# Chunk recurrence of a hybrid encoder step by VectorE scan instructions in a turning frame, with the next tile's attention and chunk rows moved between the second feed-forward products

## The chip, the cores and the metric

One Trainium2 chip, 8 cores, one program on all of them with different data. The metric is the device time in microseconds of the slowest core, the median of the runs. Cores do not exchange anything: each recomputes from the input what it needs of the frames before its own.

## The reference

One inference step of one layer over a prompt of 2 x 8192 frames of 1024 features and 16 short sample streams of 16 frames. What matters here:

```python
z = rmsnorm(x) @ w_in                      # 512 state space | 256 pooling | 256 memory queries
y_ssm = Re(C h) + D u,  h[t] = a*h[t-1] + B u[t]     # 32 groups x 16 channels, 64 complex states each
y_ssm = gelu(y_ssm); y_ssm *= sigmoid(y_ssm @ w_glu + b_glu)
y_pool = per-group linear of (trailing mean over 2/4/8/16 frames - frame)
y_mem  = 4-head attention of q into 256 memory tokens
merged = sum_b sigmoid(rmsnorm(x) @ w_gate + b_gate)_b * (branch_b @ w_br_b)
x += rmsnorm(merged @ w_out)
x += rmsnorm(((gelu(conv3(a)) * g) @ w_ffn_down))     # a, g = rmsnorm(x) @ w_ffn_up, 2 x 2816 wide
```

All data are float32 at the interface; the final states (state space, pooling, convolution) are outputs too.

## The kernel before, in words

Eight cores share two sequences: a core owns 2048 frames of one of them, plus 8 in front and two sample streams. Its frames are cut into four tiles of 520, 520, 528 and 520 columns (65, 65, 62+2+2 and 65 chunks of 8 frames; the third tile carries the two sample streams). Features lie on the 128 partitions, frames along the free dimension.

**Ahead of the tiles** (0 to about 290 us) twelve blocks of 512 earlier frames are reduced to one complex state per group (`prefix_block`, `block_sums`, `join_blocks`), GpSimd issues DMAs that copy the float32 weights in HBM to bfloat16 ones in HBM (`wbf<-wsrc`, 35 units in `CAST_ORDER`, called casts below), and the memory keys and values are made. SyncE then loads each weight unit from `wbf` into one of two rings of three buffers (`wA`, `wB`), in the order of `weight_uses`. A load waits for its own cast, and for the last use of the buffer that it overwrites. SyncE's queue is in order, and it also loads `x` and stores `y`.

**A tile** goes through `front` (products with `w_in`, pooling, attention, chunk rows), `back` (three gates and three branches, `w_out`, then the front of the next tile, then the statistics of the feed-forward norm) and `ffn` (22 pairs of products `a` and `gt`, then 8 products `dn0` to `dn7` of 44 matmuls each). Each engine has its own program with the same order of tiles. TensorE hands results over in PSUM slots of two banks: `slot_op` takes the four slots in turn and waits until the readers of the slot's last use are done; a running sum of squares holds one slot (`st_open`) for its whole length. Most matmuls go through one line (`group`, L532).

**The chunk recurrence.** Every chunk of 8 frames adds a complex vector per group, `q` (`scan_inputs` on TensorE). The state at each chunk's end is the state before, turned and damped by the eighth power of `a`, plus `q`. GpSimd does this one chunk after the other (`scan_step`), four instructions on 128 x 32 numbers each, each waiting for the one before, on `sall_of(t)`, which lies in `m2T` (in `x1F` for the first tile). `states_out` then writes `Sbf` in bfloat16, laid out chunk by chunk (`[chunk, group*2+part]`), and `s_sbf` lets go: of `s5_rows` (per group one product with `Tm` and two with `Pm`, 96 matmuls), of ScalarE's copy of `dn0` into `m2T`, and for the first tile of the load of the second tile's `x`.

**Order within the front.** For tile 1 to 3 the front stands in the `back` of the tile before: TensorE turns the chunks (`zc`), does the attention (`scores`, `mix`), the chunk rows (`u`) and the scan inputs (`q`), and only then the statistics of the feed-forward norm. ScalarE and VectorE have the same order. VectorE's pooling and its `make_h`, which releases the first feed-forward product, come behind it.

## Time and profile before

| | us |
|---|---|
| median of 3 runs | 1636.33 |
| the profiled execution's own time | 1635.53 |
| its span on the slowest core, first to last instruction | 1634.0 |
| TensorE busy | 1271.5 (78%) |
| VectorE busy | 657.9 (40%) |
| ScalarE busy | 629.5 (39%) |
| GpSimd busy | 641.0 (39%) |

The busy shares are of the span of the slowest core. The eight cores' spans lie between 1622.3 and 1634.0 us, and their mean granted TensorE clock between 0.854 and 0.859 of full speed. A matmul that is busy is not one at its peak: the granted clock says at which of two speeds it ran (1.2 or 2.4 GHz).

### The profile page before, as it was taken

The numbers are of one execution on the slowest core, as the hardware profiler recorded it, in microseconds if no ns is written. First come the engines' busy times: TensorE is split into PE (matmuls) and PEld (weight loads), VectorE is DVE, ScalarE is ACT, GpSimd is POOL, SyncE is SP. The second block draws the span as 40 slices with busy tenths as digits, with TensorE's granted clock in tenths as the row PEclk, the third lists the DMA queues.
The fourth block names the chain that finished last, engine by engine and source line by source line (L and its number), as shares of the span: only waits on it lengthen the run. The fifth ranks groups of instructions, "written<-read, shape, count | busy, mean of one in ns | idle before, by whom it ended". The sixth has DMA issues, their size and how long they took to land.

```text
span 1634.0 us, 30863 instructions; the slowest of 8 cores (1622.3 to 1634.0 us)
## 1 busy us (share of the span) xinstructions
PE 1271.5 (78%) x10368; PEld 980.5 (60%) x10368; DVE 657.9 (40%) x1181; ACT 629.5 (39%) x1341; POOL 641.0 (39%) x1402
## 2 busy tenths in 40 slices
PE   4899654782089879879996895999868889968993
PEld 1466423562057657767884774878636777856783
DVE  6777835431012555303355450223454402334522
ACT  4445212330024535323445441334546623344531
POOL 1886000166602367612443775113367722440003
PEclk9999877786559779987995997979779997988997
DMA  8767879299998213332630332543203332522331
GB/s 167 106 103 111 116 107 217 84 114 129 124 170 174 78 52 130 130 110 85 222 130 1 113 131 72 177 145 122 98 27 130 106 129 102 179 82 79 130 125 73
DMA packets 33211, 191.27 MB, mean 117 GB/s; under 512 B 9056, under 2 KB 9952, under 8 KB 18656
## 3 DMA queue, kind: packets, MB, share of 16 engines
q1 hardware_dynamic: 26000, 144.73, 26.2%
q0 software_dynamic: 7056, 44.57, 21.0%
q8 instruction: 86, 1.41, 0.3%
q14 instruction: 69, 0.57, 0.1%
HBM read 224.61 MB, written 40.70 MB: 162 GB/s over the span
## 4 chain that ended last, share of the span: by engine, by line
PE 39%; POOL 25%; issue 14%; DVE 11%; DMA 5%; ACT 3%; POOLq 1%; DVEq 0%; SPq 0%; ACTq 0%
PE ps L532 27%; POOL s_ct L1900 11%; POOL s_arena L1900 10%; DMA s_wB<-wbf 3%; DVE s_wB L1369 2%; PE ps L828 2%; DMA s_wA<-wbf 2%; PE ps L826 1%; PE ps L575 1%; DVE s_arena L1732 1%; POOLq L1897 1%; PE ps L703 1%; PE ps L546 1%; PE ps L566 1%; POOL wbf L2030 1%
## 5 line engine op out<-in xcount | busy, mean ns | idle before, releaser
L532 PE MATMUL ps<-s_arena,s_wA 128*128 128x260 bf16 (+1 forms) x6784 | 836.9, 282 | 111.0 <-DVE s_arena L1819 44.1
L532 PEld LDWEIGHTS ps<-s_arena,s_wA 128*128 128x128 bf16 x6784 | 664.9, 99 | 261.0 <-issue 145.2
L1985 POOL TENSOR_TENSOR s_arena<-s_arena 128x520 f32<-128x520 f32 (+1 forms) x64 | 97.7, 1548 | 397.5 <-DVE s_arena L1732 397.5
L1900 POOL TENSOR_TENSOR s_ct<-s_arena,s_A 128x32 f32<-128x32 f32 x522 | 173.4, 332 | 72.8 <-POOL s_arena L1900 0.4
L1732 DVE SCALAR_TENSOR_TENSOR s_arena<-s_arena,s_prm,s_rstd 128x520 f32<-128x520 f32 (+1 forms) x64 | 85.8, 1387 | 270.3 <-ACT s_rstd L1034 270.3
L1900 POOL TENSOR_TENSOR s_arena<-s_arena,s_ct 128x32 f32<-128x32 f32 x522 | 154.2, 295 | 74.8
L1740 DVE SCALAR_TENSOR_TENSOR s_arena<-s_arena,ps 128x520 f32<-128x520 f32 (+1 forms) x96 | 66.9, 697 | 227.7 <-ACT s_arena L1148 136.1
L1827 DVE SCALAR_TENSOR_TENSOR s_arena<-s_arena,s_prm 128x520 f32<-128x520 f32 (+1 forms) x88 | 67.6, 768 | 182.5 <-ACT s_ahist L1286 182.5
L1148 ACT ACTIVATE s_arena<-ps,s_hbias 128x520 f32<-128x520 f32 (+1 forms) x96 | 66.5, 696 | 180.5 <-PE ps L532 180.4
L1269 ACT COPY s_arena<-s_ahist 128x2 f32<-128x2 f32 x132 | 21.0, 190 | 204.4 <-PE ps L532 202.8
L546 PE MATMUL ps<-s_sq,s_onesb 128*128 128x260 bf16 (+1 forms) x256 | 53.6, 308 | 58.3 <-ACT s_sq L1011 57.7
L1011 ACT ACTIVATE s_sq<-s_arena 128x520 bf16<-128x520 f32 (+1 forms) x128 | 78.5, 633 | 33.9 <-POOL s_arena L1985 9.9
L1281 ACT ACTIVATE s_arena<-ps,s_prm 128x520 f32<-128x520 f32 (+1 forms) x132 | 81.2, 658 | 0.0
L1295 ACT COPY s_arena<-ps 128x520 f32<-128x520 f32 (+1 forms) x32 | 18.9, 591 | 160.9 <-PE ps L532 89.6
L826 PE MATMUL ps<-s_Tm,s_arena 128*65 128x128 bf16 (+1 forms) x128 | 38.6, 301 | 53.8 <-POOL s_arena L1974 53.8
L2003 POOL TENSOR_TENSOR s_arena<-s_arena 128x520 bf16<-128x520 f32 (+1 forms) x32 | 41.2, 1288 | 91.9 <-DVE s_arena L1740 91.9
L1830 DVE SCALAR_TENSOR_TENSOR s_arena<-s_arena,s_prm 128x520 f32<-128x520 f32 (+1 forms) x88 | 67.2, 763 | 9.9 <-DVE s_arena L1827 0.9
L546 PEld LDWEIGHTS ps<-s_sq,s_onesb 128*128 128x128 bf16 x256 | 22.3, 99 | 75.6 <-issue 73.1
L566 PE MATMUL ps<-s_arena,s_wA 128*128 128x512 bf16 x192 | 48.7, 403 | 24.4 <-ACT s_arena L1308 24.2
L1175 ACT ACTIVATE s_arena<-ps 65x1024 bf16<-65x1024 f32 (+1 forms) x16 | 16.3, 1020 | 121.3 <-PE ps L828 121.3
L1819 DVE TENSOR_TENSOR s_arena<-ps,s_arena 128x520 bf16<-128x520 f32 (+1 forms) x88 | 61.1, 694 | 1.2 <-ACT s_arena L1247 0.8
L828 PE MATMUL ps<-s_Pm,s_arena 64*65 64x128 bf16 (+1 forms) x256 | 60.7, 334 | 0.0
(206 smaller groups left out, 1591.0 us busy)
## 6 DMA issues: line engine op xcount, KB each, us to landing
s_wA<-wbf SPq DMA_DIRECT2D x85, 1024.0 KB, 5.8
wbf<-wsrc POOLq DMA_DIRECT2D x22, 1024.0 KB, 20.1
s_wA<-wbf SPq DMA_DIRECT2D x32, 704.0 KB, 4.1
s_wA<-xpre POOLq DMA_DIRECT2D x12, 1024.0 KB, 11.6
s_wB<-wbf SPq DMA_DIRECT2D x20, 512.0 KB, 6.9
s_arena<-xT SPq DMA_DIRECT2D x3, 2080.0 KB, 20.2
yT<-s_arena SPq DMA_DIRECT2D x3, 2080.0 KB, 7.4
wbf<-wsrc POOLq DMA_DIRECT2D x8, 704.0 KB, 77.7
```

The source lines that it names most:

```text
L532: ins = pe.matmul(ap[:, hf, 0:hn], lh, rh[:, hf * hn:(hf + 1) * hn], start=kc == 0, stop=kc == kcn - 1)
L546: ins = pe.matmul(ap[:, hf, 0:hn], onesb[:], src[:, hf * hn:(hf + 1) * hn], start=kc == 0, stop=kc == 7)
L828: ins = pe.matmul(o, Sbf[r0:r0 + 64, 0:ncn, g2 * 2 + ri], Pm[r0:r0 + 64, ri, g2, :], start=False, stop=ri == 1)
L1011: ac.activation(out=sq[:, u % 3, 0:n], in_=src, func=AF.Square, scale=scale).then_inc(s_sq, 1)
L1148: ac.activation(out=halves(tA[:, ot % 4, :], t), in_=ap[:, :, 0:t["hn"]], func=AF.Tanh, scale=0.5, bias=hbias[:, br * 8 + ot:br * 8 + ot + ...
L1281: ac.activation(out=dst, in_=src, func=AF.Identity, scale=prm[:, P_WDW + jq * 3 + 2:P_WDW + jq * 3 + 3], bias=prm[:, P_BDW + jq:P_BDW + jq ...
L1732: v.scalar_tensor_tensor(out=dst[:, 0:n], in0=m2T[:, ot, 0:n], scalar=prm[:, gofs + ot:gofs + ot + 1], in1=rstd[:, i % 2, 0:n], op0=ALU.mu ...
L1740: v.scalar_tensor_tensor(out=halves(dst, t), in0=halves(tA[:, ot % 4, :], t), scalar=1.0, in1=ap[:, :, 0:hn], op0=ALU.add, op1=ALU.mult).t ...
L1827: m = mark(v.scalar_tensor_tensor(out=cb[:, HC:W], in0=ab[:, HC - 1:W - 1], scalar=wd[1], in1=cb[:, HC:W], op0=ALU.mult, op1=ALU.add))
L1830: v.scalar_tensor_tensor(out=cb[:, HC:W], in0=ab[:, HC - 2:W - 2], scalar=wd[0], in1=cb[:, HC:W], op0=ALU.mult, op1=ALU.add).then_inc(s_c2, 1)
L1900: step(po_.tensor_tensor(out=out, in0=a, in1=b, op=op))
L1985: po_.tensor_tensor(out=x[:, ot, 0:n], in0=x[:, ot, 0:n], in1=tf[:, u % 3, 0:n], op=ALU.add).then_inc(s_x2, 1)
```

## The change

1. **The recurrence on VectorE.** The frame turns with the state: `q` of chunk c is multiplied by the conjugate of the c-th power of the unit turn (`turn_inputs`), after which the damping `rho` is real, and real and imaginary part are two independent first-order recurrences, each done for all columns of a part by one `tensor_tensor_scan` per group slot and part number (`decay`, 2 x 16 instructions for each part of up to `RW` = 33 chunks); `states` turns the result back and writes `Sbf`, now laid out with the chunks next to each other. The table of turns `rot` is made once by GpSimd (`turns`).
2. **The order.** For tiles 1 to 3 turning the chunks, attention, chunk rows and scan inputs leave the front and stand between `dn0` and `dn7` of the tile before, on TensorE and ScalarE; VectorE has them (`front_rest`) behind its last feed-forward gate. The last tile has no such work between its products.
3. **Branches.** `s5_rows` is cut in four and stands beside the products of `gate11`, `s5_columns` beside those of `gate20`, for the first tile as for the others (there they stood behind `gate21`).
4. **First tile.** Its pooling goes from VectorE to GpSimd (`first_pooling`), `join_blocks` goes behind the first `make_h`, and the casts, one to every third scan step until now, are issued 3 ahead of the pooling, 4 behind it, and one to each addition of `back`. The load of the second tile's `x` no longer waits for the scan.

Core of the diff:

```diff
-    Sbf = h2F.bitcast(BF16)[:, 0:66 * 32].rearrange("p (c x) -> p c x", x=32)
+    scA = h2F[:, 0:32 * 66].rearrange("p (g r c) -> p g r c", g=16, r=2)
...
+    Sbf = zsF.bitcast(BF16).rearrange("p (g r c) -> p g r c", g=16, r=2)
...
+    scB = convR[:, 0:32 * 66].rearrange("p (g r c) -> p g r c", g=16, r=2)
...
+    def scan_parts(t):
+        parts = []
+        for sg in t["segs"]:
+            c0, cn = sg["c0"] // L, sg["n"] // L
+            parts += [(sg["sid"], a, min(a + RW, c0 + cn), a == c0) for a in range(c0, c0 + cn, RW)]
+        return parts
...
+        def s5_rows(t, k):
             j, ncn = t["j"], t["nc"]
...
+            if k == 0:
+                pe.wait_ge(s_sbf, j + 1)
+            ap, fs = slot_op(("y", j, k))
+            for gl in range(8):
+                g = k * 8 + gl
+                r0, g2 = 64 * (g // 16), g % 16
+                o = ap[0:ncn, gl // 4, (gl % 4) * 128:(gl % 4 + 1) * 128]
+                pe.matmul(o, U[:, g, 0:ncn], Tm[:, g, :], start=True, stop=False)
+                for ri in range(2):
+                    ins = pe.matmul(o, Sbf[r0:r0 + 64, g2, ri, 0:ncn], Pm[r0:r0 + 64, ri, g2, :], start=False, stop=ri == 1)
+            ins.then_inc(fs, 1)
...
             gate_branch(t, 1, 0, wg, wb, 2, 1024, ypT, after=dn_tail if j else None)
-            if j:
-                s5_rows(t)
             wg = weights("gate11")
-            gate_branch(t, 1, 4, wg, wb, 2, 1024, ypT)
-            if j:
-                s5_columns(t)
+            gate_branch(t, 1, 4, wg, wb, 2, 1024, ypT, beside=lambda ot: s5_rows(t, ot - 4))
             wg = weights("gate20")
             wb = weights("brm")
             for h in range(4):
                 freed(pe, ("o", j, h))
-            gate_branch(t, 2, 0, wg, wb, 2, 1024, ymT)
-            if j:
-                glu(t)
+            gate_branch(t, 2, 0, wg, wb, 2, 1024, ymT, beside=lambda ot: s5_columns(t, ot) if ot < 2 else None)
+            glu(t)
             wg = weights("gate21")
             gate_branch(t, 2, 4, wg, wb, 2, 1024, ymT)
-            if j == 0:
-                s5_rows(t)
-                s5_columns(t)
-                glu(t)
...
+            nt = mains[j + 1] if j + 1 < NM else None
             for ot in range(8):
+                if nt is not None:
+                    if ot == 0:
+                        chunk_turn(nt)
+                    elif ot == 1:
+                        chunk_rows(nt)
+                    elif ot == 2:
+                        attention_ready(nt)
+                        scores(nt, 0)
+                    elif ot == 3:
+                        scan_inputs(nt)
+                        mix(nt, 0)
+                    elif ot == 4:
+                        scores(nt, 1)
+                    elif ot < 7:
+                        mix(nt, ot - 4)
+                        scores(nt, ot - 3)
+                    else:
+                        mix(nt, 3)
                 w, i = weights(f"dn{ot}")
...
+            ac.preload_act_table_set(LNEXP)
+            nt = mains[j + 1] if j + 1 < NM else None
             for ot in range(8):
+                if nt is not None:
+                    if ot == 0:
+                        ac.wait_ge(s_gl, NFF * (j + 1))
+                        zc_out(nt, 0)
+                        zc_out(nt, 1)
+                    elif ot == 1:
+                        u_out(nt)
+                    elif ot == 2:
+                        probs(nt, 0)
+                    elif ot == 3:
+                        q_out(nt)
+                        inv_den(nt, 0)
+                    elif ot == 4:
+                        probs(nt, 1)
+                    elif ot < 7:
+                        inv_den(nt, ot - 4)
+                        probs(nt, ot - 3)
+                    else:
+                        inv_den(nt, 3)
...
+            attended(t, 0)
+            turn_inputs(t)
+            attended(t, 1)
+            parts = scan_parts(t)
+            decay(t, parts[0])
+            attended(t, 2)
+            for pt in parts[1:]:
+                decay(t, pt)
+            attended(t, 3)
+            states(t)
...
+        def turn_inputs(t):
...
+            for k in range(3):
+                freed(v, ("q", j, k))
+            for (sid, a, b, first) in scan_parts(t):
+                v.tensor_tensor(out=scB[:, :, 0, a:b], in0=scA[:, :, 1, a:b], in1=turn(a, b, 1), op=ALU.mult)
+                m = mark(v.tensor_tensor(out=scB[:, :, 1, a:b], in0=scA[:, :, 0, a:b], in1=turn(a, b, 1), op=ALU.mult))
+            v.wait_ge(s_dv, m)
+            for (sid, a, b, first) in scan_parts(t):
+                m = mark(v.tensor_tensor(out=scA[:, :, :, a:b], in0=scA[:, :, :, a:b], in1=both(turn(a, b, 0)), op=ALU.mult))
+            v.wait_ge(s_dv, m)
+            v.tensor_tensor(out=scA[:, :, 0, 0:ncn], in0=scA[:, :, 0, 0:ncn], in1=scB[:, :, 0, 0:ncn], op=ALU.add)
+            m = mark(v.tensor_tensor(out=scA[:, :, 1, 0:ncn], in0=scA[:, :, 1, 0:ncn], in1=scB[:, :, 1, 0:ncn], op=ALU.subtract))
+            v.wait_ge(s_dv, m)
+
+        def decay(t, pt):
+            sid, a, b, first = pt
+            if first and sid:
+                v.wait_ge(s_const["sst"], 16)
+            if not first:
+                end = scB[:, :, :, a - 1]
+                mark(v.tensor_tensor(out=ct1[:], in0=end, in1=rot[:, 0, :, RW - 1:RW].broadcast_to([128, 16, 2]), op=ALU.mult))
+                m = mark(v.tensor_tensor(out=ct2[:], in0=end[:, :, ::-1], in1=rot[:, 1, :, RW - 1:RW].broadcast_to([128, 16, 2]), op=ALU.mult))
+                v.wait_ge(s_dv, m)
+                v.tensor_tensor(out=bst[:, :, 0], in0=ct1[:, :, 0], in1=ct2[:, :, 0], op=ALU.subtract)
+                m = mark(v.tensor_tensor(out=bst[:, :, 1], in0=ct1[:, :, 1], in1=ct2[:, :, 1], op=ALU.add))
+                v.wait_ge(s_dv, m)
+            for g in range(16):
+                for r in range(2):
+                    ini = Sst[:, sid, g, r:r + 1] if first else bst[:, g, r:r + 1]
+                    m = mark(v.tensor_tensor_scan(out=scB[:, g, r, a:b], data0=rho[:, g:g + 1].broadcast_to([128, b - a]),
+                                                  data1=scA[:, g, r, a:b], initial=ini, op0=ALU.mult, op1=ALU.add))
+            v.wait_ge(s_dv, m)
+
+
+        def states(t):
+            j = t["j"]
+            for (sid, a, b, first) in scan_parts(t):
+                m = mark(v.tensor_tensor(out=scA[:, :, :, a:b], in0=scB[:, :, :, a:b], in1=both(turn(a, b, 0)), op=ALU.mult))
+            v.wait_ge(s_dv, m)
+            for (sid, a, b, first) in scan_parts(t):
+                m = mark(v.tensor_tensor(out=scB[:, :, :, a:b], in0=scB[:, :, :, a:b], in1=both(turn(a, b, 1)), op=ALU.mult))
+            v.wait_ge(s_dv, m)
+            for sg in t["segs"]:
+                c0, cn, sid = sg["c0"] // L, sg["n"] // L, sg["sid"]
+                e = c0 + cn - 1
+                m = mark(v.tensor_single_scalar(out=Sbf[:, :, :, c0], in_=Sst[:, sid], scalar=1.0, op=ALU.mult))
+                for r, op in ((0, ALU.subtract), (1, ALU.add)):
+                    v.tensor_tensor(out=Sbf[:, :, r, c0 + 1:c0 + cn], in0=scA[:, :, r, c0:e], in1=scB[:, :, 1 - r, c0:e], op=op)
+                v.wait_ge(s_dv, m)
+                for r, op in ((0, ALU.subtract), (1, ALU.add)):
+                    m = mark(v.tensor_tensor(out=Sst[:, sid, :, r], in0=scA[:, :, r, e], in1=scB[:, :, 1 - r, e], op=op))
+                v.wait_ge(s_dv, m)
+            v.memset(tick[:, 0:1], 0.0).then_inc(s_sbf, 1)
...
             gate(NFF - 1)
+            if j + 1 < NM:
+                front_rest(mains[j + 1])
...
-        join_blocks()
         m0 = mains[0]
         v.wait_ge(s_x[0], x_count(0))
         make_h(hT, xb_of(m0), m0["n"], 0, "in", 0)
+        join_blocks()
         front(m0)
...
-        def scan_step(t, pos):
...
-        def ffn(t):
-            more = t["j"] + 1 < NM
-            nt = mains[t["j"] + 1] if more else None
-            if more:
-                scan_start(nt)
-                for pos in range(nt["nc"]):
-                    scan_step(nt, pos)
-                states_out(nt)
...
-            for ot in range(8 if j else 0):
+            for ot in range(8):
                 u = tf_at[("b2", j, ot)]
                 freed(po_, ("b", j, 1, ot))
                 freed(po_, ("b", j, 2, ot))
+                if j == 0:
+                    cast_weights(1)
...
-        cast_weights(2)
-        po_.wait_ge(s_s0, 1)
-        scan_start(mains[0])
-        for pos in range(mains[0]["nc"]):
-            scan_step(mains[0], pos)
-            if pos % 3 == 0 and n_cast[0] < len(CAST_ORDER):
-                cast_weights(1)
-        assert n_cast[0] == len(CAST_ORDER)
-        states_out(mains[0])
+        cast_weights(3)
+        first_pooling(mains[0])
+        cast_weights(4)
         for t in mains:
             back(t)
-            ffn(t)
...
-                sp.wait_ge(s_sbf, 1)
+                full_wait(sp, ("pe16", 1))
                 load_x(mains[1])
```

## Rows read from the trace of the kernel before

**Rows 1.** The page: busy time of TensorE, then its granted clock in 40 slices.

```profile
PE 1271.5 (78%) x10368; PEld 980.5 (60%) x10368; DVE 657.9 (40%) x1181; ACT 629.5 (39%) x1341; POOL 641.0 (39%) x1402
...
PEclk9999877786559779987995997979779997988997
```

**Rows 2.** The page: the chain that ended last, by line.

```profile
PE ps L532 27%; POOL s_ct L1900 11%; POOL s_arena L1900 10%; DMA s_wB<-wbf 3%; DVE s_wB L1369 2%; PE ps L828 2%; DMA s_wA<-wbf 2%; PE ps L826 1%; PE ps L575 1%; DVE s_arena L1732 1%; POOLq L1897 1%; PE ps L703 1%; PE ps L546 1%; PE ps L566 1%; POOL wbf L2030 1%
```

**Rows 3.** Waits of TensorE, 290 to 600 us: us in total, times, longest.

```profile
PE ps L826 <- POOL s_arena L1974: 53.8, 1, 53.8
PE ps L532 <- DMA s_wA<-wbf: 19.9, 1, 19.9
```

**Rows 4.** Line 1900, the scan steps on GpSimd: ns min/median/max, first and last start.

```profile
L1900 POOL TENSOR_TENSOR s_ct<-s_arena,s_A x522: 250/252/1267, 320.4 to 1317.6; 128x32 f32<-128x32 f32 x174
```

**Rows 5.** Waits of TensorE for squares, 575 to 760, 840 to 1090, 1150 to 1400 us.

```profile
PE ps L546 <- ACT s_sq L1011: 13.5, 1, 13.5
...
PE ps L546 <- ACT s_sq L1011: 21.0, 2, 19.1
...
PE ps L546 <- ACT s_sq L1011: 6.1, 2, 4.3
```

**Rows 6.** Timeline of TensorE: start, us, instruction, count, idle before.

```profile
336.95 3.63 PE L532 MATMUL ps<-s_arena,s_wA 128*128 128x260 bf16 x16 [3.46 <-DVE s_ymp L1665]
...
577.75 7.57 PE L532 MATMUL ps<-s_arena,s_wA 128*128 128x260 bf16 x32 [4.88 <-DVE s_arena L1610]
...
674.57 16.70 PE L532 MATMUL ps<-s_arena,s_wA 128*128 128x260 bf16 x148 [0.69 <-DVE s_arena L1819]
...
733.33 1.95 PE L532 MATMUL ps<-s_arena,s_wA 128*128 128x260 bf16 x16
...
764.35 3.65 PE L532 MATMUL ps<-s_arena,s_wA 128*128 128x260 bf16 x16
...
886.62 8.41 PE L532 MATMUL ps<-s_arena,s_wA 128*128 128x260 bf16 x32 [6.81 <-DVE s_arena L1610]
```

**Rows 7.** Timeline of GpSimd and VectorE, 536 to 577 us: the first tile's end of front.

```profile
536.73 13.12 POOL L1985 TENSOR_TENSOR s_arena<-s_arena 128x520 f32<-128x520 f32 x8 [19.34 <-DVE s_arena L1732]
...
567.82 1.27 DVE L1632 TENSOR_TENSOR s_arena<-s_arena 128x1068 f32<-128x1068 f32 x1
...
576.84 3.44 DVE L1610 SCALAR_TENSOR_TENSOR s_arena<-s_arena,s_prm,s_rstd 128x520 bf16<-128x520 f32 x5 [0.16 <-issue]
```

**Rows 8.** Windows of the second tile: us, then busy of PE, PEld, DVE, ACT, POOL, granted clock.

```profile
752.00:757.00 5.00, 5.00 (x24) 3.28 (x23) 0.00 (x0) 1.02 (x1) 0.00 (x0) 0.50 0.00 0
...
852.00:875.00 23.00, 16.55 (x198) 13.85 (x196) 10.41 (x27) 15.28 (x31) 4.45 (x6) 0.61 0.13 47
```

**Rows 9.** Weight loads of TensorE by form, 740 to 764 us: busy, mean ns.

```profile
L828 PEld LDWEIGHTS ps<-s_Pm,s_arena 64*65 64x65 bf16 x63 | 9.3, 193 | 3.5
L826 PEld LDWEIGHTS ps<-s_Tm,s_arena 128*65 128x65 bf16 x32 | 4.0, 126 | 3.3
```

**Rows 10.** Timeline of TensorE: 32 transposes of 128 columns, then 44 matmuls of `dn`.

```profile
548.22 4.09 PE L703 MATMUL ps<-s_identb,s_arena 128*65 128x128 bf16 x32 [1.69 <-DVE s_arena L1672]
...
712.77 5.08 PE L532 MATMUL ps<-s_arena,s_wA 128*128 128x260 bf16 x44
```

**Rows 11.** VectorE by form, from 545 us on: busy, mean ns, idle before.

```profile
L1632 DVE TENSOR_TENSOR s_arena<-s_arena 128x1068 f32<-128x1068 f32 x2 | 2.5, 1270 | 0.1
...
L1646 DVE SCALAR_TENSOR_TENSOR s_arena<-s_arena 64x16 bf16<-64x16 f32 x8 | 1.4, 170 | 0.2
```

**Rows 12.** DMA queues (packets, MB, share): 380 to 420, 480 to 510; issues, 340 to 380 us.

```profile
q0 software_dynamic: 181, 3.83, 82.8%
q1 hardware_dynamic: 178, 0.67, 9.9%
...
q1 hardware_dynamic: 443, 2.71, 39.8%
...
s_wA<-wbf SPq DMA_DIRECT2D x2, 1024.0 KB, 65.7
```

515 lines of the change are left out of this document (230 added, 285 removed).

## The prediction

> **What bounds the kernel now.** I read the page first. TensorE is busy for 78% of the span and runs below full clock in many slices [rows 1]. The chain of waits gives 21% of the span to the two halves of GpSimd's scan line and 27% to TensorE's large products [rows 2]. So it is TensorE, with holes that the scan makes, and the waits have to be read tile by tile.
>
> In the first tile TensorE waits 53.8 us in one piece for `Sbf` and 19.9 us for a weight load [rows 3]. The scan starts at 320.4 us [rows 4], and `s5_rows` can't start before it ends. In tiles 1 to 3 the scan lies beside the feed-forward of the tile before, and only its tail shows, as the copy of `dn0` waits for it and so the squares do: 13.5, 19.1 and 4.3 us [rows 5]. The timeline shows the rest: `gate10` of the first tile at 336.95, first feed-forward product at 577.75, `dn0` behind 16 of the 148 matmuls that start at 674.57, so at 676.4, next `gate10` at 733.33 [rows 6].
>
> The span is 1634.0 us, the profiled execution 1635.5, the median 1636.3. I sum against the second. The median is 0.8 above it, and I add that at the end.
>
> **The new chain on VectorE, price per tile.** A 1068-element float32 instruction takes 1.270 us and a 16-element one 0.170 [rows 11], so 1.05 ns for an element and 0.153 fixed. `turn_inputs` has four instructions of about 528 elements (0.71), two of 1056 (1.26) and two of 1040 (1.24), together 7.8. `states` has four of 1056, two of 1024 (1.23) and three small ones: 8.0, with waits 8.4. The scan instruction is not in the trace. The nearest row is the 16-element one. At the price of an ordinary instruction a scan of 33 columns is (33 x 1.05) + 153 = 188 ns. An element also has to wait for the one before it, which no row prices. I take 0.22, near the row; bounds 0.17 (the row itself, nothing for the columns) and 0.35 (twice the row). 64 of them take 14.1 us (11 to 22), the joint between two parts 0.8. With four `attended` of 0.7 and small waits the chain from `q` to `s_sbf` is 35 us, against 129 of GpSimd. The tile with the samples has four parts, so 128 scans, 64 of them on two columns (0.16): 10.2 us more, and 3.2 for its extra small instructions.
>
> The Trainium skill, "VectorE: DVE Perf Modes", section on the TRN2 errata, says that every VectorE instruction on SBUF data pays a fixed latency, and advises 512 elements or more. The trace agrees: 0.15 of the 0.17 us of the 16-element row is fixed [rows 11]. This speaks against 64 scans of 33 columns. The Trainium skill, "DVE: opcode table, instruction layouts, handler registers and perf-mode slots", section Datapath and trigger behaviour, gives the scan half throughput, which no run here shows; worked out from it, 33 columns would take an estimated 222 ns, and the sum would be as it is.
>
> **Sum, first tile, up to its feed-forward (577.75).** The scan inputs are there just ahead of 320. They come a few us earlier when `make_h` no longer waits for `join_blocks` (I take 5), and VectorE then needs 35. `yp_out`, which `gate10` waits for, is behind this chain, so `gate10` starts at about 350, 13 later than now [rows 6]. A matmul takes 0.115 us (44 in 5.08 [rows 10]), so from there TensorE needs 11 for `gate10` (80 matmuls and a cold start), 19 for `gate11` with `s5_rows`, 10 for `gate20`, 4 for glu, 9 for `gate21`, 24 for branch 0 (208), 17 for out (144), 15 for the front (128), and 9 for the norm: it would reach the feed-forward at 468. But the weights are late. While casts of the up weights run, queue 0 and queue 1 get the same number of packets, 181 and 178 in 40 us; a cast takes 10.5 us, and a load of 128 packets 29 us [rows 12]. Two loads issued between 340 and 380 took 66 us in the middle, one behind the other [rows 12]. During the casts of the down weights a load takes 128/443 x 30 = 8.7 us [rows 12]. After the change up0 to up3 are cast by 365; up4 is issued with the first addition at about 384, and up4 to up10 fill 392 to 466. gate21, gate00, `x` and brs0 land ahead of that. Then gate01 lands at 421, brs1 at 448, out0 at 470, and with 9 to 10 each out1, in0, in1 and up0 at 480, 489, 498, 507. Branch 0's second half runs from 448, out to 488, the front's products to 506, the feed-forward starts at 515. **First tile: -62.** Its bounds are -110 (loads never late) and -35 (casts bunch up and the first loads fall among them).
>
> **Fronts of the other tiles.** GpSimd has the residual added at 549.85, but pooling starts at 567.82, and `make_h` at 576.84 [rows 7], as VectorE stands in the attention until then. After the change pooling follows at once: -17.9. The second tile ends its front in the same way, with a wait of 6.81 for `make_h` ahead of its first product [rows 6], and I take the third to be alike. The first of these is in the sum above; the other two give **-36**. What is late next is the pooling itself, 9 us in which TensorE is idle, and the clock falls as it does now.
>
> **Between the `dn` products.** The interval is 57.0 us now (676.4 to 733.33), of which 13.5 are the wait; with waits of 19.1 and 4.3 the others are 62.6 and 47.8. The moved work keeps TensorE busy for 16.5 us in 23 at a clock of 0.61 [rows 8]; at full clock 10 to 12. 32 transposes take 4.09 us at half clock, and 44 matmuls of `dn` 5.08 [rows 10], so each piece's evictions have 5 us of cover. Not covered: `dn5` and `dn6` take the slots of `mix` 1 and 2, which wait for ScalarE's reciprocal and for VectorE, 2 us each. New length 41 + 12 + 4.5 = 57.5: +0.5, -5, +9.7, **+5** together (bounds -6 and +25).
>
> **`s5_rows`.** The 96 matmuls fill the 20.3 us ahead of 764.35, and the product behind them takes 3.65 us instead of 1.95 [rows 6]. TensorE is busy for all of 752 to 757, yet the granted clock is 0.50, the lower level, 1.2 GHz [rows 8]. The weight loads from the strided `Sbf` take 193 ns with 64 rows, those of `Tm`'s product from contiguous columns 126 with 128 rows [rows 9]. The change makes `Sbf` contiguous and puts each quarter beside 20 large matmuls. A matmul of the transposes' kind takes 0.128 us at half clock [rows 10]: 96 take 12.3, at full clock half of it. I take 10. With the 1.7 of the product behind, -11 in each of three tiles, **-33** (bounds -15 and -48). The first tile's is hidden by the loads.
>
> **Sample tile.** VectorE starts on `q` about 23 us into the `dn` interval and waits for `mix` 1 and 3, so it ends near 62, just when the norm of `dn` is ready. With 13.4 us more it ends at 76: the residual scaling and the gate products queue behind it in order, and four slots fill. **+13** once (0 to +30).
>
> Sum: -62 - 36 + 5 - 33 + 13 = -113. 1635.5 - 113 + 0.8 = 1523.
>
> **Costed at nothing.** `turns` on GpSimd lies beside the prefix blocks, where it waits for TensorE anyway; without that it would cost the 20 us of some 55 small instructions. `first_pooling` ends about 321 and is needed at 350. The earlier load of `x` goes ahead of the late ones. GpSimd idles in the feed-forward from now on; VectorE loses nothing by it.
>
> **Rivals.**
> - *Casts don't bind.* If casts leave gaps, the first tile is bound by TensorE: 468 instead of 515, so 1476. For it: x, gate21 and gate00 do fit in a gap. Against: the equal packets [rows 12]. The Trainium skill, "DMA: Bandwidth & Descriptors", section Queues, rings and completion order, says that an engine goes round its queues packet by packet; by that rule, which the trace agrees with, this rival falls.
> - *VectorE's chain outlasts its cover.* At 0.35 us a scan each tile's chain is 8 longer, the sample tile's 17, and the rest may be mispriced by as much. Every tile's `back` then starts late: 3 in two tiles after the slack, 17 in the sample tile, the same again for the rest, and 6 in the first tile's loads, 52: 1575. For it: 64 instructions in series with everything else in order behind them. Against: 5 us of slack to `s_sbf` in plain tiles.
> - *Slower than before.* The same place with a scan at 0.7 us: past the slack every scan shows in full. 320 scans of 0.48 more make 154, less three times 5 of slack: 139, so 1662; it breaks even at about 0.62. No row is near that for so few elements.
> - *Half of it only.* `s5_rows` stays at half clock (-15 instead of -33) and the slots stall TensorE 2 us at five more of the `dn` products of a tile (+14 to +20 in three tiles with what covers them): 1557.
>
> **Chances.** Forecast 0.50, casts don't bind 0.15, half only 0.18, chain outlasts 0.12, slower 0.02, other 0.03. About 2% (33 us) is what a measurement of this kernel can tell from no change. The range takes in both of the neighbours and most of the third: 1470 to 1570. Faster by over 2% 0.95, within 2% 0.03, slower 0.02.
>
> **What the new profile should show.** One stretch of DMA waits of TensorE between 400 and 510, 35 to 50 us in all, with `gate10` at 350 and the first feed-forward product at 515. From the end of `in1`'s products to the next feed-forward 9 to 13 us. `dn` intervals of 57. `s5_rows` at 10 us in each tile with loads near 100 ns. A stop of over 10 us in `gate10` of the third tile alone. Scans of 0.19 to 0.25 us. I would be wrong if a scan takes over 0.4, if the loads arrive as in a quiet stretch, or if the granted clock between `dn` products falls to 0.5.

## The result, and the profile of the changed kernel

The changed kernel takes 1576.7 us (median of 4 runs, 1573.8 to 1577.3), the kernel before 1635.8 on the same chip: ratio 0.964 (0.962 to 0.966), 59 us less. The forecast was 1523 and its range ended at 1570: the sign was right, half of the gain is missing. In some executions, of any of these kernels, one die ran at a lower granted clock and took some per cent longer; all ratios leave these out.

First the page: busy time of TensorE, then its granted clock in 40 slices, of the changed kernel's slowest core [rows 1].

```profile
PE 1228.0 (78%) x10348; PEld 951.0 (60%) x10368; DVE 754.7 (48%) x1577; ACT 625.9 (40%) x1335; POOL 357.8 (23%) x425
...
PEclk9999975757866989999996999899799999978997
```

VectorE has taken 97 us of work and GpSimd has lost 283. The span fell by 61.8 us. Where it fell is read from TensorE's timeline at the same points as in [rows 6]. Columns: start, us, instruction, count, idle before and who ended it.

```profile
362.80 3.62 PE L544 MATMUL ps<-s_arena,s_wA 128*128 128x260 bf16 x16 [21.48 <-DVE s_ymp L1657]
...
452.48 3.62 PE L544 MATMUL ps<-s_arena,s_wA 128*128 128x260 bf16 x16 [30.38 <-DMA s_wB<-wbf]
...
494.30 3.63 PE L544 MATMUL ps<-s_arena,s_wA 128*128 128x260 bf16 x16 [27.75 <-DMA s_wB<-wbf]
...
552.80 7.88 PE L544 MATMUL ps<-s_arena,s_wA 128*128 128x260 bf16 x32 [6.15 <-DVE s_arena L1622]
...
688.29 6.73 PE L544 MATMUL ps<-s_arena,s_wA 128*128 128x260 bf16 x44 [2.55 <-DVE s_ymp L1689]
...
698.78 6.73 PE L544 MATMUL ps<-s_arena,s_wA 128*128 128x260 bf16 x44 [2.54 <-DVE s_ymp L1689]
...
711.15 1.95 PE L544 MATMUL ps<-s_arena,s_wA 128*128 128x260 bf16 x16
...
743.88 3.62 PE L544 MATMUL ps<-s_arena,s_wA 128*128 128x260 bf16 x16
...
838.80 3.27 PE L544 MATMUL ps<-s_arena,s_wA 128*128 128x260 bf16 x10 [10.19 <-DVE s_arena L1622]
```

These are, in order: `gate10` of the first tile; the two products that wait for the loads of `brs0` and `brs1`; the first feed-forward product; `dn5` and `dn6`; `gate10` of the second tile; the gate product behind the last quarter of `s5_rows`; the second feed-forward. With the same points in the other tiles the span divides like this (each profile's slowest core, us):

| stretch | before | after | change | forecast |
|---|---|---|---|---|
| start to the first feed-forward product | 577.8 | 552.8 | -25.0 | -62 |
| three intervals `dn0` to next `gate10` | 56.9, 61.6, 48.0 | 61.0, 60.9, 61.3 | +16.6 | +5 |
| `gate10` to `out`, tiles 1 and 2; `gate10` of tile 3 to the end | 90.2, 89.8, 282.6 | 82.5, 91.4, 273.9 | -14.8 | -20 |
| `out` to the feed-forward, tiles 1 and 2 | 63.1, 61.2 | 45.1, 43.2 | -35.9 | -36 |
| feed-forward up to `dn0`, three tiles | 302.8 | 300.1 | -2.7 | 0 |

Nearly three quarters of the miss (37 of 51 us) lie ahead of the first feed-forward product. The slowest core isn't the same one in both profiles (1 before, 2 after); in the mean of the eight cores this stretch fell from 572.6 to 542.1 us, by 30.5. There the waits of TensorE, 290 to 600 us, are these (us in total, times, longest) [rows 3]:

```profile
PE ps L544 <- DMA s_wB<-wbf: 58.1, 2, 30.4
PE ps L544 <- DVE s_ymp L1657: 21.5, 1, 21.5
PE ps L792 <- DVE s_ymp L1689: 9.6, 1, 9.6
PE ps L544 <- DVE s_ct L1612: 7.2, 1, 7.2
```

The 53.8 us for GpSimd's scan are gone, and the 19.9 for a load of the A ring. In their place stand 58.1 us for two loads of the B ring and 38.3 for VectorE. The second is the new chain. The first shows in SyncE's queue of the same core (start, us from the first issue to the last of the row, line, transfer, count):

```profile
374.27 22.14 SPq L2161 DMA_DIRECT2D s_wA<-wbf  x2
396.51 0.38 SPq L2169 DMA_DIRECT2D s_arena<-xT  x1
397.03 0.33 SPq L2161 DMA_DIRECT2D s_wB<-wbf  x1
409.23 0.32 SPq L2161 DMA_DIRECT2D s_wA<-wbf  x1
422.19 0.32 SPq L2161 DMA_DIRECT2D s_wB<-wbf  x1
```

That is gate21 at 374.3 and gate00 at 396.4, each when a gate before it has given back its buffer, then `x`, brs0, gate01 and brs1. And GpSimd's first cast beside its additions:

```profile
403.67 0.49 POOL L2088 DMA_DIRECT2D wbf<-wsrc  x1 [63.27 <-DVE s_arena L1806]
```

Issue to landing, of `x` and brs0 (issues 396 to 398 us), then of gate01 (405 to 415):

```profile
s_arena<-xT SPq DMA_DIRECT2D x1, 2080.0 KB, 24.6
...
s_wB<-wbf SPq DMA_DIRECT2D x1, 512.0 KB, 55.1
...
s_wA<-wbf SPq DMA_DIRECT2D x1, 1024.0 KB, 73.9
```

So `x` lands at 421.1, brs0 at 452.1, gate01 at 483.1, and TensorE has brs1 at 494.3.

The scan itself is as forecast. Its line (ns min/median/max, first and last start) answers to [rows 4]:

```profile
L1764 DVE TENSOR_TENSOR_SCAN s_arena<-s_rho,s_Sst,s_arena x192: 207/259/289, 339.1 to 1280.8; 128x33 f32<-128x33 f32 x128, 128x2 f32<-128x2 f32 x64
L1764 DVE TENSOR_TENSOR_SCAN s_arena<-s_rho,s_bst,s_arena x128: 246/254/285, 346.6 to 1291.9; 128x32 f32<-128x32 f32 x96, 128x29 f32<-128x29 f32 x32
```

One takes 0.26 us, but they overlap: 32 of them take 5.8 us, so 0.18 each against the 0.22 that I took.

### The profile page after: what moved, and what is told of

It reads as the page before. It is cut to its first block, busy times and chain, and to the rows that moved or that the text cites. A ratio compares the mean times of both kernels' runs of the same rounds, so it can differ in the third digit from the quotient of the medians.

```text
span 1572.2 us, 29298 instructions; the slowest of 8 cores (1557.8 to 1572.2 us)
## 1 busy us (share of the span) xinstructions
PE 1228.0 (78%) x10348; PEld 951.0 (60%) x10368; DVE 754.7 (48%) x1577; ACT 625.9 (40%) x1335; POOL 357.8 (23%) x425
## 4 chain that ended last, share of the span: by engine, by line
PE 56%; DVE 14%; issue 10%; ACT 6%; POOL 5%; DMA 4%; another core or an unknown queue 4%; DVEq 0%; ACTq 0%; POOLq 0%; SPq 0%
PE ps L544 43%; DMA s_wA<-wbf 3%; ACT s_arena L1275 2%; DVE s_arena L1874 2%; DVE s_arena L1866 2%; PE ps L833 2%; PE ps L578 2%; POOL s_arena L2048 2%; DVE s_arena L1764 2%; PE ps L587 2%; PE ps L831 1%; DMA s_arena<-wsrc 1%; DVE s_wB L1380 1%; PE ps L558 1%
## 5 line engine op out<-in xcount | busy, mean ns | idle before, releaser
L544 PE MATMUL ps<-s_arena,s_wA 128*128 128x260 bf16 (+1 forms) x6784 | 844.5, 283 | 186.0 <-DMA s_wB<-wbf 58.1
L2048 POOL TENSOR_TENSOR s_arena<-s_arena 128x520 f32<-128x520 f32 (+1 forms) x64 | 103.1, 1641 | 740.4 <-DVE s_arena L1798 740.4
L1806 DVE SCALAR_TENSOR_TENSOR s_arena<-s_arena,ps 128x520 f32<-128x520 f32 (+1 forms) x96 | 66.9, 697 | 257.5 <-PE ps L544 124.5
L1798 DVE SCALAR_TENSOR_TENSOR s_arena<-s_arena,s_prm,s_rstd 128x520 f32<-128x520 f32 (+1 forms) x64 | 81.5, 1320 | 98.9 <-ACT s_rstd L1051 98.4
L558 PE MATMUL ps<-s_sq,s_onesb 128*128 128x260 bf16 (+1 forms) x256 | 50.4, 292 | 23.3 <-ACT s_sq L1028 19.5
L2088 POOL DMA_DIRECT2D wbf<-wsrc x35 | 18.4, 526 | 212.0 <-DVE s_arena L1806 138.8
L578 PE MATMUL ps<-s_arena,s_wA 128*128 128x512 bf16 x184 | 46.1, 399 | 25.2 <-ACT s_arena L1319 23.9
L1243 ACT ACTIVATE s_arena<-s_arena 128x520 bf16<-128x520 f32 (+1 forms) x88 | 58.6, 666 | 5.3 <-DVE s_arena L1877 5.3
L2060 POOL TENSOR_TENSOR s_arena<-s_arena 128x520 f32<-128x520 f32 (+1 forms) x32 | 41.4, 1292 | 80.4 <-DVE s_arena L1806 80.3
L1270 ACT COPY s_arena<-ps 128x264 f32<-128x264 f32 (+3 forms) x154 | 55.4, 406 | 0.0
L587 PE MATMUL ps<-s_arena,s_wA 128*128 128x512 bf16 x180 | 52.2, 385 | 2.6 <-DVE s_arena L1589 2.6
L1622 DVE SCALAR_TENSOR_TENSOR s_arena<-s_arena,s_prm,s_rstd 128x520 bf16<-128x520 f32 (+1 forms) x64 | 43.8, 756 | 21.5 <-ACT s_rstd L1051 21.0
L1057 ACT ACTIVATE s_arena<-s_wA 128x4096 bf16<-128x4096 bf16 x12 | 43.5, 3626 | 16.5 <-DMA s_wA<-xpre 16.4
```

The source lines that it names most:

```text
L544: ins = pe.matmul(ap[:, hf, 0:hn], lh, rh[:, hf * hn:(hf + 1) * hn], start=kc == 0, stop=kc == kcn - 1)
L578: ins = pe.matmul(ap[:, :], xs[:, kc, q * 128:(q + 1) * 128], wing[:, kc, :], start=kc == 0, stop=kc == 7)
L587: ins = pe.matmul(ap[:, :], xs[:, kc, q * 128:(q + 1) * 128], wing[:, kc, :], start=kc == 0, stop=kc == 7)
L1798: v.scalar_tensor_tensor(out=dst[:, 0:n], in0=m2T[:, ot, 0:n], scalar=prm[:, gofs + ot:gofs + ot + 1], in1=rstd[:, i % 2, 0:n], op0=ALU.mu ...
L1806: v.scalar_tensor_tensor(out=halves(dst, t), in0=halves(tA[:, ot % 4, :], t), scalar=1.0, in1=ap[:, :, 0:hn], op0=ALU.add, op1=ALU.mult).t ...
L2048: po_.tensor_tensor(out=x[:, ot, 0:n], in0=x[:, ot, 0:n], in1=tf[:, u % 3, 0:n], op=ALU.add).then_inc(s_x2, 1)
```

## Experiments

All ratios are to the kernel before in runs on the same chip, with their 95% intervals. The rows come from different chips, and the changed kernel was not run again beside the others, so two ratios whose intervals meet are not told apart. As the eight cores differ by up to 19 us at the first feed-forward product (534 to 553 us in the changed kernel) and hardly behind it, the stage times below are means of the eight cores of a profiled execution:

| kernel | ratio | first `gate10` | first feed-forward | from there to the end |
|---|---|---|---|---|
| changed kernel | 0.964 (0.962 to 0.966) | 359.2 | 542.1 | 1022.4 |
| casts early | 0.958 (0.948 to 0.969) | 361.4 | 539.1 | 1023.0 |
| no up and down casts | 0.929 (0.925 to 0.933) | 362.9 | 489.4 | 1023.5 |
| casts late | 0.956 (0.952 to 0.960) | 359.5 | 528.9 | 1023.9 |
| casts in small packets | 0.942 (0.940 to 0.944) | 357.5 | 504.5 | 1028.0 |
| `yp_out` early | 0.962 (0.958 to 0.966) | 347.2 | 535.3 | 1025.1 |
| join first | 0.960 (0.958 to 0.962) | 356.9 | 541.1 | 1021.9 |
| scores ahead of mix | 0.957 (0.948 to 0.967) | 363.3 | 544.9 | 1013.0 |
| `Sbf` strided | 0.994 (0.989 to 0.999) | 368.4 | 551.2 | 1070.2 |
| one block, `Sbf` contiguous | 0.975 (0.973 to 0.978) | 359.3 | 551.9 | 1034.3 |
| small packets, scores first | 0.937 (0.936 to 0.939) | 357.3 | 507.0 | 1020.0 |
| the same, casts late | 0.932 (0.931 to 0.933) | 356.6 | 489.0 | 1027.0 |
| the same, casts early | 0.939 (0.936 to 0.942) | 356.8 | 513.7 | 1014.0 |

**The casts: how much, and which property of them.** The first kernel issues most of the casts earlier:

```diff
-        cast_weights(3)
+        cast_weights(7)
         first_pooling(mains[0])
-        cast_weights(4)
+        cast_weights(7)
```

> Seven up weights are cast on GpSimd's queue ahead of the first tile's pooling and seven more behind it (three and four in the changed kernel), so 14 of 16 stand in the queue by 340 us instead of 7, and the rest go out with the additions. Theory (the casts that are issued at 404 to 424 us run beside the loads of the second branch and cost the two waits of 30.4 and 27.8 us): the two waits fall to under 20 together, the first feed-forward product moves from 552.8 to 500 to 515, and the time from 1576.7 to 1525 to 1540. Rival (TensorE and the chain of VectorE bind the first tile, and the casts only fill a gap): below 5 us, 1570 or more. Second rival (the loads of gate21, gate00 and x, that now fall in a gap, take the waits instead): the waits move ahead of 400 and half of the gain is left, 1550.

The expectation miscounts the units: there are 11 up and 8 down units, and the first three casts of the seven are still those of `brs1`, `out0` and `out1`. So all eleven up units stand in the queue by 340 us. The result is not told from the changed kernel, and the first feed-forward product comes 3 us earlier, less than the cores differ. The waits only moved: on its slowest core the B ring's loads are waited for four times, 45.0 us in all. Neither the theory's 500 to 515 nor its 1525 to 1540 came; issuing the casts earlier doesn't help.

The second leaves the casts of the up and down units out (its feed-forward reads one gate unit in their place):

```diff
-CAST_ORDER = ["kv", "in0", "in1"] + TILE_UNITS + UP_UNITS + DOWN_UNITS
+CAST_ORDER = ["kv", "in0", "in1"] + TILE_UNITS
```

> The casts of the 16 up and the down weight units are left out; the feed-forward reads the bf16 weights of one gate unit in their place, so its products are those of other weights and the output isn't the reference's. All loads and all instructions of the engines stay. Theory (casts compete with the loads of the first tile): with no cast after the tile units the two waits of 58 us are gone and the first feed-forward product starts at 485 to 500, time 1505 to 1520; this is the whole of what casts cost. Rival (loads are slow by themselves or late because of GpSimd's additions): waits of 30 us and more stay, time over 1545.

Here too it is 11 and 8 units. The feed-forward starts 53 us earlier, and no wait for a load is among TensorE's seven longest there. From `gate10` to there it takes 126.4 us instead of 182.9: without these casts the stretch takes 126, waits for VectorE included (I had 118), and the casts cost 56. All loads are still made, so by themselves they are not late.

**Which rule makes a load slow beside a cast.** The DMA queues of the changed kernel, 415 to 455 us (packets, MB, share of 16 engines' time; queue 0 has the casts, queue 1 the loads):

```profile
q0 software_dynamic: 178, 3.74, 80.5%
q1 hardware_dynamic: 185, 0.87, 13.6%
```

The same numbers of packets, but on average 21 KB in one of the casts and under 5 in one of the loads. In the trace 114 of the casts' 178 packets carry 32 KB each and the other 64 carry 4 bytes. If that is the rule, what counts is not how many bytes the casts move but how large their packets are. An up unit is contiguous in both tensors, and goes as few large packets. With padding behind each row of the copy it can't:

```diff
-    wbf = nc.dram_tensor("wbf", [NU, 128, UCAP], BF16, kind="Internal").ap()
+    wbf = nc.dram_tensor("wbf", [NU, 128, UCAP + 64], BF16, kind="Internal").ap()
```

> The rows of the bf16 copy of the weights in DRAM get 64 columns of padding, nothing else, so a cast of an up unit can't be one contiguous transfer: it goes as 128 packets of a quarter of the size instead of 32. Theory P (a load beside casts gets one packet for each packet of a cast, so it goes at the pace of the casts' packets): the loads of brs0 and brs1 then take 10 to 15 us instead of 55 to 72, the waits of 30.4 and 27.8 us fall below 20 together, the first tile from gate10 to the feed-forward 190 to about 150, ratio about 0.94. Theory V (the bytes of casts and loads together fill the DMA engines and it is their sum that TensorE waits for): waits only move, the stretch stays above 175 us, ratio 0.96.

The same view of this kernel, the same stretch:

```profile
q0 software_dynamic: 487, 3.47, 68.2%
q1 hardware_dynamic: 487, 2.87, 31.9%
```

Again one packet for one packet, but the casts' are now 7 KB on average, 8 KB without the small ones. The casts move nearly as much as before (3.47 MB against 3.74) and the loads 3.3 times as much. On the slowest core the waits for the B ring fell from 58.1 to 14.7 us, and 10.5 for the A ring came in; in the mean of the cores the stretch from `gate10` to the feed-forward fell from 182.9 to 147.0. Theory P is borne out and theory V is out. The loads' own packets did not get much faster: by the shares in the two views one took 0.47 us in the changed kernel and 0.42 here, one of the casts' 2.9 and 0.90. Theory P had the size too good: a load of `brs` still takes 26 us from issue to landing, not 10 to 15. One edit of one line gives 36 of the 56 us; 5 of them are given back in the first feed-forward (102.7 instead of 97.6 up to `dn0`), where the casts now end. The Trainium skill, "DMA: Bandwidth & Descriptors", section Queues, rings and completion order, states that a DMA engine goes round its queues and changes only between packets. The trace agrees: 487 and 487.

**Casts late.** The same number of casts, all beside GpSimd's second row of additions:

```diff
                 freed(po_, ("b", j, 2, ot))
-                if j == 0:
-                    cast_weights(1)
...
                 freed(po_, ("b", j, 0, ot))
-                if j == 0 and n_cast[0] < len(CAST_ORDER):
-                    cast_weights(1)
+                if j == 0:
+                    cast_weights(min(2, len(CAST_ORDER) - n_cast[0]))
```

> The 15 casts that stand beside GpSimd's two rows of additions in the first tile all stand beside the second row (two each), so none is issued until both loads of brs have landed and branch 2 is done. Same number of casts and bytes. Theory P (what costs is that the casts run beside the loads of brs0 and brs1): these loads land in 5 to 10 us each, both waits go, feed-forward starts at 495 to 510, and the casts of up4 to up10 must then keep ahead of the feed-forward, which takes one unit in 8.7 us against 10.5 us a cast: it may lose 5 to 20 us there; ratio 0.935 to 0.95. Theory V (all bytes must be moved before the feed-forward whatever their order): the wait moves into the feed-forward and nothing is gained, ratio 0.96.

Neither theory as it stands. Both waits for `brs` are gone as P says, but two others come, for the loads of the A ring (`out` and `in`), which now meet the casts (core 2 of this kernel, TensorE's timeline):

```profile
467.60 3.62 PE L544 MATMUL ps<-s_arena,s_wA 128*128 128x260 bf16 x16 [17.13 <-DMA s_wA<-wbf]
...
499.27 3.59 PE L544 MATMUL ps<-s_arena,s_wA 128*128 128x260 bf16 x16 [21.37 <-DMA s_wA<-wbf]
```

13 of 53 us are gained, ratio 0.956 and not 0.935 to 0.95. A feed-forward that waits for late up units was my fear, and it costs 2 us only (99.4 instead of 97.6).

**The first tile's chain on VectorE.**

```diff
             decay(t, parts[0])
+            if j == 0:
+                yp_out(t)
             attended(t, 2)
```

> In the first tile yp_out stands ahead of states on VectorE, behind the scan instructions, so gate10 need not wait for the whole chain. Theory: gate10 starts 8 to 10 us earlier (wait of 21.5 falls to about 12), but the loads of the second branch are late anyway, so the first feed-forward product moves by 0 to 4 us, ratio 0.962 to 0.964. Rival (the first tile is bound by the chain of VectorE and not by the casts): all of the 8 to 10 us show at the feed-forward, ratio 0.958.

The edit puts `yp_out` behind the first half of the scans, not behind all of them as the expectation says. `gate10` starts 12 us earlier in the mean. The wait of 21.5 us for `yp_out` is gone, and on core 2 TensorE stands for the `attended` of the same chain (line L1689) instead, 6.0 us ahead of `gate10` and 3.8 behind its first product; the 9.1 us ahead of these are in the changed kernel too (9.6). Of the 12 us, 7 are left at the first feed-forward product, as one load wait of 45.3 us (core 2) takes back the rest. So a good part of an earlier `gate10` is lost again, more than the rival says and less than the theory. The ratio is not told from the changed kernel's.

```diff
+        join_blocks()
         m0 = mains[0]
         v.wait_ge(s_x[0], x_count(0))
         make_h(hT, xb_of(m0), m0["n"], 0, "in", 0)
-        join_blocks()
```

> The join of the prefix blocks stands ahead of the first tile's make_h again, as in the kernel before. I had forecast 5 us earlier scan inputs from the move. Theory (the move only moved the wait: TensorE stands 7.2 us for the join's slot behind the new place, and q came at 323.5 us against 317 to 319 before): gate10 of the first tile starts 3 to 5 us earlier than 362.8, and part of it reaches the end, ratio 0.961 to 0.964. Rival (the move gained 5 us and something else made the scan inputs late): gate10 starts 4 to 6 us later, ratio 0.966.

`gate10` comes 2.3 us earlier in the mean (4.3 on the core shown above), the feed-forward 1.0. Why moving it had gained nothing is in the changed kernel's list of waits: `s_ct L1612`, 7.2 us, as TensorE's next use of the slot that the join reads waits for it. The move gained nothing and cost 1 to 2 us by the stage times; the two ratios are not told apart.

**Between the `dn` products.** `mix` holds a slot until `attended`, which waits for ScalarE's reciprocal, and the reciprocal stands behind other work on ScalarE. `dn5` and `dn6` take these slots. The experiment gives each piece more distance:

```diff
-                        mix(nt, ot - 4)
                         scores(nt, ot - 3)
+                        mix(nt, ot - 4)
...
-                        inv_den(nt, ot - 4)
                         probs(nt, ot - 3)
+                        inv_den(nt, ot - 4)
```

> Scores of the next piece stand ahead of the mix of the piece before between the second products, and on ScalarE the exponentials ahead of the reciprocal; nothing else changes. Theory (dn5 and dn6 stand 2.5 us each for the slot that mix holds until VectorE's attended, which waits for ScalarE's reciprocal; and the clock falls after each so that they take 6.7 instead of 5.1): both stops go, 2 x (2.5 + 1.6) = 8 per tile, 20 to 25 in three tiles, 1552 to 1557. Rival (VectorE's chain of the next tile binds the interval whatever the order): within 5 us of 1576.7.

The intervals fall from 60.9, 61.2 and 61.5 to 54.6, 54.8 and 54.9. The stops are gone, and `dn` is at its full pace (core 0, TensorE's timeline):

```profile
663.23 5.08 PE L544 MATMUL ps<-s_arena,s_wA 128*128 128x260 bf16 x44
...
670.42 5.08 PE L544 MATMUL ps<-s_arena,s_wA 128*128 128x260 bf16 x44 [0.46 <-ACT s_arena L1121]
```

Each had taken 6.73 behind its stop. So a stop of 2.5 us cost 4.2, since the products behind it ran at the lower level for a while. The interval gives back 6.3 and not twice 4.2, partly as waits of 0.5 us stand in their place. And 1.6, 6.2 and 1.2 us of it come back in the gate branches, as VectorE's chain gains less than TensorE does: on core 0 it ends 7.0 us behind the start of the second tile's `gate10`, in the changed kernel 5.8. In the sample tile TensorE waits 5.8 us for VectorE's products (L1806) and 5.6 for `attended`, in the changed kernel 7.2 and 1.4. Of 19.3 us 9.4 are left (1022.4 to 1013.0). Theory and rival each hold for half. The ratio's interval is too wide to tell it; on top of the small packets it is 0.937 against 0.942 with intervals that don't meet.

**`s5_rows`: stride or place.** The change did both. One kernel undoes the stride, the other the place:

```diff
-    Sbf = zsF.bitcast(BF16).rearrange("p (g r c) -> p g r c", g=16, r=2)
+    Sbf = zsF.bitcast(BF16).rearrange("p (c g r) -> p g r c", g=16, r=2)
```

> Sbf is laid out with the chunk as its slowest index again, as in the kernel before, so that the weight loads of its product are strided; the placing of the quarters beside the gate branches stays. Theory A (the stride of the weight load made the 96 matmuls slow: 193 ns a load of Sbf before, 106 ns now): 16 loads in a quarter of 24 matmuls cost about 0.09 us more each, 5 us and more a tile in three tiles, 15 to 20 in all, 1592 to 1597. Theory B (the placing beside large matmuls keeps the clock up, and the stride matters little): under 5 us.

It costs 48 us behind the first feed-forward product, over twice what theory A gave, and 9 ahead of it, and the ratio falls back to 0.994: nearly all of the gain is gone. The weight loads (second tile, 745 to 783 us: busy, mean ns) are as in [rows 9]:

```profile
L833 PEld LDWEIGHTS ps<-s_Pm,s_arena 64*65 64x65 bf16 x64 | 9.5, 193 | 2.8 <-issue 0.3
```

against this of the changed kernel, 720 to 745 us:

```profile
L833 PEld LDWEIGHTS ps<-s_Pm,s_arena 64*65 64x65 bf16 x64 | 4.4, 106 | 2.5
```

The 96 matmuls take 17.8 us instead of 12.8, the 5 us of theory A. The next part is on VectorE, where I had not looked. In the new kernel it writes `Sbf` itself, 1024 numbers of 2 bytes in an instruction (720 to 760 us, strided):

```profile
L1782 DVE TENSOR_TENSOR s_arena<-s_arena 128x1024 bf16<-128x1024 f32 x2 | 9.1, 4744 | 0.0
```

and contiguous, in the changed kernel, 700 to 720 us:

```profile
L1782 DVE TENSOR_TENSOR s_arena<-s_arena 128x1024 bf16<-128x1024 f32 x2 | 2.4, 1222 | 0.0
```

Writing with a stride of 64 bytes takes 3.9 times as long, 7 us more in each tile, at the end of the chain that the gate branches wait for: a stop of 6.8 us for line L1806 stands in `gate10` of its second tile, where the changed kernel has 0.2. 5 and 7 are 12 of the 18 us that this tile loses. Some 5 more are gate products at the lower level: behind the stop and behind three of the four quarters stands one that takes 3.2 to 3.7 us and not 1.95 (core 3), where the changed kernel has one such product in all. The Trainium skill, "SBUF — State Buffer", section Door 1: The DMA port swizzle, states that successive accesses within the same 16 bytes run at full rate and that each one that crosses to another 16 bytes pays. The two rows agree.

```diff
-            gate_branch(t, 1, 4, wg, wb, 2, 1024, ypT, beside=lambda ot: s5_rows(t, ot - 4))
+            for k in range(4):
+                s5_rows(t, k)
+            gate_branch(t, 1, 4, wg, wb, 2, 1024, ypT)
```

> The four quarters of s5_rows and the two of s5_columns stand in one block again, as in the kernel before, with Sbf contiguous as in the changed kernel. Theory (the strided layout was what made the 96 matmuls slow; TensorE takes 12.8 us for them beside the gate branches): with contiguous loads the block takes 11 to 14 us, the stretch from gate10 to out keeps its 82.5 and 91.4 us within 3, total within 10 us of the changed kernel's ratio of 0.964. Rival (interleaving with 16-matmul products keeps the clock up): the block falls to a granted clock of 0.5, takes 17 to 20 us and leaves the product behind it cold, +6 to +9 us a tile, ratio 0.975 to 0.98.

The kernel also moves the two pieces of `s5_columns` into a block behind `gate11`, so what it measures is the place of both. The rival is closer in the time of the block and in the ratio, but a tile loses 5.1, 4.0 and 2.0 us and not 6 to 9. The block takes 16.8 us, and the product behind it runs at the lower level (core 4, TensorE's timeline, then the window 727 to 741 us with a granted clock of 0.62):

```profile
725.07 0.61 PE L544 MATMUL ps<-s_ymp,s_wB 128*128 128x260 bf16 x4
742.27 3.65 PE L544 MATMUL ps<-s_arena,s_wA 128*128 128x260 bf16 x16
```

```profile
727.00:741.00 14.00, 14.00 (x80) 7.65 (x79) 1.78 (x3) 3.06 (x3) 4.16 (x3) 0.62 0.16 65
```

So strided in a block 20.3 us [rows 6], strided in quarters 17.8, contiguous in a block 16.8, contiguous in quarters 12.8. Behind the first feed-forward product the place is worth 12 us and the stride 48, of which VectorE's wait is 7 in each tile; ahead of it the block costs another 10. The granted clock in two windows of the changed kernel, while quarters and large products alternate:

```profile
725.00:730.00 5.00, 5.00 (x42) 3.54 (x43) 2.08 (x3) 1.35 (x2) 4.47 (x3) 1.00 0.20 80
730.00:735.00 5.00, 5.00 (x42) 3.55 (x42) 1.37 (x2) 1.38 (x2) 1.28 (x1) 1.00 0.24 103
...
742.00:749.00 7.00, 7.00 (x58) 5.05 (x58) 0.53 (x2) 2.17 (x3) 0.00 (x0) 0.76 0.96 363
```

TensorE was busy throughout in the first two of these windows, in that of the block and in that of [rows 8], and the clock was 1.00, 1.00, 0.62 and 0.50. In the first two it did quarters and large products in turn, in the last two the small matmuls alone; 0.50 is 1.2 GHz and 1.00 is 2.4. Taking turns doesn't hold the clock up for certain: behind the last quarter it falls here too (0.76 from 742 to 749, the product of 3.62 us at 743.88), in the first tile behind two quarters (products of 3.49 and 3.56 us at 385.34 and 392.45), and with the strided `Sbf` behind the third as well (0.50 from 771.2 to 775.0 on core 3).

**Together.** The last three kernels have padded rows and scores ahead of mix; they differ in when the casts are issued.

> Both edits that gained by themselves in one kernel: the padded rows of the bf16 weights (casts in small packets) and scores ahead of mix, probs ahead of the reciprocal. If they are independent, the ratio is that of the padded rows, 0.942, less what the swap takes out of tiles 1 to 3: 3.8 and 1.0 us in two and 6 in the last, so 0.942 less 0.007: 0.935. If the order between the second products only moves the wait into the gate branches, it stays at 0.942.

0.937, where 0.935 was worked out: the two add up nearly.

> As the one before, with the 15 casts beside GpSimd's second row of additions. With small packets the loads lose little to casts already, and the late casts made the feed-forward's loads wait 39.5 us, so nothing is gained: 0.935 to 0.94. If the contest of loads and casts is still what binds (25 us of waits for loads are left in the kernel with padded rows), it gains 10 us more: 0.928.

0.932, between the two cases. (The 39.5 us that the expectation names were waits for `out` and `in`, ahead of the feed-forward.) It gains 18 us at the first feed-forward product, of which 8 are given back inside it (111.2 instead of 103.0 up to `dn0`, as the up units come late). At 1524.9 us this is the best kernel of the study.

> Padded rows and the swapped order, with seven casts ahead of the first pooling and seven behind it (that is brs1, out0, out1 and all eleven up units; the eight down units with the additions). DMA engines are idle between 320 and 400 us in the changed kernel, and this fills them. With small packets the loads of gate21, gate00 and x get half of the bandwidth, and all up units are cast by about 430: 5 to 15 us less than with the padded rows alone, 0.928 to 0.932. If TensorE is bound elsewhere by then, 0.935.

0.939, not told from the first one's 0.937: early casts gain nothing. The first feed-forward product comes 6.7 us later, and 6.0 of it are given back behind it. From 400 to 420 us 201 packets of casts stand beside 204 of loads, `x` lands 36.5 us after its issue (14.3 in the first of the three), and `brs` is waited for 24.8 us on the slowest core. Filling the DMA engines' idle time with casts was worth no more than it cost the loads that came next.

## Why the prediction was wrong, and where it was right

**The first tile, -62 forecast, -25 measured: the step that failed.** The sum said "gate21, gate00, `x` and brs0 land ahead of that", that is by 392, then gate01 at 421 and brs1 at 448, and 67 us from brs1 to the feed-forward. The last term is 58.5. On the slowest core the whole miss is in brs1, 46 us late (494.3), and the rows above split it. gate00 is issued at 396.4 and not at 380, as it waits for the buffer of gate11 and `gate10` had started 13 late: 16 us. `x`, 2 MB in front of brs0 in the same queue, which I had counted as landed in the gap, ends at 421.1: 13 more. And behind it three loads and not two go beside the casts, in 31, 31 and 11 us, 73 for 56: 17. The price of a load beside casts was right (31 for 29) and so was the rule behind it; the number that pay it and the time at which they begin were wrong. I had taken a gap in the casts as room for what would be issued in it, and left out the queue that issues. TensorE's waits for loads came to 60.0 us there, for 35 to 50.

The experiments split the miss in another way. The forecast adds 350 for `gate10`, 118 for TensorE and 47 for the casts. In the mean of the cores `gate10` starts at 359.2, the stretch takes 126.4 without the casts, and the casts cost 56.5: 9, 8 and 10 us too little, 27 together. The slowest core adds the rest: there `gate10` is 13 late and the casts cost 63 (190.0 us against 127.4 on the slowest core without them). So the term for the casts is the largest part of the miss but not the only one; the 8 us of the stretch by itself stay unexplained.

`gate10`'s own 13 us: the chain accounts for 4 (39 us from `q` to `gate10`, for 35), the join's place for 2 to 4, and the 5 us for `make_h` were not there. The rival "casts don't bind" falls: without up and down casts the feed-forward starts 53 us earlier.

On VectorE's 4 us the trace has a hint. One of its instructions, beside the first pooling on GpSimd, takes 1.77 us:

```profile
328.95 1.77 DVE L1739 TENSOR_TENSOR s_arena<-s_arena,s_rot 128x512 f32<-128x512 f32 x1
```

and 0.68 in the other tiles, where GpSimd has nothing to do at that time. No run here took the pooling away, so its cause is only argued.

**Between the `dn` products, +5 forecast, +16.6 measured.** The place (`dn5` and `dn6`, slots of `mix`) and the length of the stops (2.5 us) were right. The term for what stands behind a stop was missing: the next 44 matmuls take 6.73 us and not 5.08, which is 3.3 us of each interval. With both gone the interval is 54.6. (The second interval before, which the sum took as 62.6, is 61.6 in the trace.)

**`s5_rows` and the sample tile, -20 together, -14.8 measured.** 12.8 us for 10, with weight loads at 106 ns for "near 100". The slow product behind the last quarter remained (3.62 us at 743.88); I had counted its 1.7 us as gained. By its own figures the term was also 12 a tile (20.3 to 10, and 1.7) and not 11, which would have made the forecast 1520. The two tiles without samples gained 7.7 and 8.7 us. The tile with the samples pays 8.9 more than the one before it (91.4 against 82.5) and has a stop of 7.2 us in `gate10`, for "over 10". The term's reason was only half known, though: that contiguous `Sbf` also spares VectorE 7 us a tile stood in no step, because [rows 9] showed a weight load and I priced VectorE's write by an ordinary instruction, which is right only when it is contiguous.

**Fronts, -36 forecast, -35.9 measured.** The wait went as the sum had it; no run undoes VectorE's order alone. The pooling of 9 to 10 us is what is left (10.19 us ahead of 838.80).

**The VectorE chain.** 0.18 us a scan for 0.22. The rivals with slower scans fall. The number of "VectorE's chain outlasts its cover", 1575, is near the result by accident: its mechanism isn't there, as in the second tile's `gate10` TensorE waits 0.2 us for VectorE. "Half of it only" falls too: the quarters ran at a granted clock of 1.00 and only two of the `dn` products of a tile were stopped, though these two and what stood behind them cost 11.6 us more than forecast, for the 14 to 20 that it had put on five.
